# Expert retrieval on Trainium2: second gather ring 8 deep, gathers of the two tables alternating, coefficients in groups of four, next experts chosen behind the eighth dot product

### What does this kernel compute?

```python
D_MODEL, SEQ, DEPTH = 1024, 512, 2
PEER_HEADS, PEER_NKEYS, PEER_EXPERTS, PEER_QDIM, PEER_TOPK = 8, 128, 128 * 128, 128, 16

def peer_ffn(h, w_query, sub_keys, u_tab, v_tab):
    ...
        q = (hb @ w_query).reshape(bsz, PEER_BLOCK, PEER_HEADS, 2, half)
        s = jnp.einsum("bthpd,hpnd->bthpn", q, sub_keys).astype(jnp.float32)
        s1, i1 = lax.top_k(s[..., 0, :], PEER_TOPK)
        s2, i2 = lax.top_k(s[..., 1, :], PEER_TOPK)
        cand = (s1[..., :, None] + s2[..., None, :]).reshape(bsz, PEER_BLOCK, PEER_HEADS, ncand)
        cidx = (i1[..., :, None] * PEER_NKEYS + i2[..., None, :]).reshape(bsz, PEER_BLOCK, PEER_HEADS, ncand)
        top, pos = lax.top_k(cand, PEER_TOPK)
        eidx = jnp.take_along_axis(cidx, pos, axis=-1)
        gate = jax.nn.softmax(top, axis=-1)
        act = jax.nn.gelu(jnp.einsum("bthkd,btd->bthk", u_tab[eidx], hb).astype(jnp.float32))
        coef = (gate * act).astype(hb.dtype)
        return jnp.einsum("bthk,bthkd->btd", coef, v_tab[eidx])
```

### What was edited?

The v ring has 8 buffers instead of 16. POOL asks for four u blocks, then alternates u and v with v four ranks behind, and ends a step with four v blocks. The Gelu and the coefficients are computed in four groups of four ranks, each once its dot products are done (DVE forms a group's coefficients one dot product later, the last group's right behind rank 15), and the diagonals of a group follow its coefficients. The choice of the next step's experts stands behind the dot product of rank 7. DVE waits for the step's Exp and takes the reciprocal ahead of the step's first dot product. The choice still waits until all v matmuls of the step before are done. No arithmetic is left out.

```diff
--- before.py
+++ after.py
@@ -1536,7 +1536,11 @@
                 v.inc(nc.vector.tensor_tensor(xs, xs, K.ps[:, u, :], ALU.add))
 
 
-RING_U, RING_V = 8, 16
+RING_U, RING_V = 8, 8
+GROUP = 4
+GROUPS = PK // GROUP
+SELECT_AT = 7
+V_BEHIND = 4
 
 
 def select_experts(K, v, dve, sc, S, idx, gate):
@@ -1713,24 +1717,31 @@
 
             def body(c, turn, _, last):
                 lv = LoopSteps(K, dve)
+
+                def coefficients(par, q):
+                    cs = slice(q * GROUP, (q + 1) * GROUP)
+                    dve.wait_ge(K.gelu_done, turn * 2 * GROUPS + par * GROUPS + q + 1)
+                    nc.vector.scalar_tensor_tensor(coef[par][:, cs], gl[:, cs], rden, ex[par][:, cs],
+                                                   ALU.mult, ALU.mult).then_inc(K.coef_done, 1)
+
                 for par in range(2):
+                    dve.wait_ge(K.soft_done, turn * 2 + par + 1)
+                    lv.link(nc.vector.reciprocal(rden, den[par]))
                     for k in range(PK):
                         g = par * PK + k
 
                         dve.wait_ge(K.u_arrived[g % RING_U], (l * (NT * PAIRS) + turn) * (16 * 2 * PK // RING_U) + 16 * (g // RING_U + 1))
                         nc.vector.scalar_tensor_tensor(ub[g % RING_U], ub[g % RING_U], 1.0, row(h3, c),
                                                        ALU.mult, ALU.mult, accum_out=dots[:, k:k + 1]).then_inc(K.u_free, 1)
-
-                    dve.wait_ge(K.soft_done, turn * 2 + par + 1)
-                    lv.link(nc.vector.reciprocal(rden, den[par]))
-                    dve.wait_ge(K.gelu_done, turn * 2 + par + 1)
-                    nc.vector.scalar_tensor_tensor(coef[par], gl, rden, ex[par], ALU.mult, ALU.mult).then_inc(K.coef_done, 1)
-
-                    dve.wait_ge(K.v_free, turn * 2 * PK + RING_V + par * PK)
-                    dve.wait_ge(K.scored, turn * 2 + par + 2)
-                    lv.link(nc.vector.tensor_copy(sc, K.ps[:, 7 - par, 0:256]))
-                    select_experts(K, lv, dve, sc, S, idx[1 - par], gate[1 - par])
-                    nc.vector.tensor_scalar(negm[1 - par], gate[1 - par][:, 0:1], -1.0, None, ALU.mult).then_inc(K.selected, 1)
+                        if k == SELECT_AT:
+                            dve.wait_ge(K.v_free, turn * 2 * PK + RING_V + par * PK)
+                            dve.wait_ge(K.scored, turn * 2 + par + 2)
+                            lv.link(nc.vector.tensor_copy(sc, K.ps[:, 7 - par, 0:256]))
+                            select_experts(K, lv, dve, sc, S, idx[1 - par], gate[1 - par])
+                            nc.vector.tensor_scalar(negm[1 - par], gate[1 - par][:, 0:1], -1.0, None, ALU.mult).then_inc(K.selected, 1)
+                        if k % GROUP == 0 and k:
+                            coefficients(par, k // GROUP - 1)
+                    coefficients(par, GROUPS - 1)
                 lv.end_turn()
 
             over_turns(dve, body)
@@ -1740,20 +1751,22 @@
             with pool.Fori(0, NT * PAIRS) as turn:
                 for par in range(2):
                     pool.wait_ge(K.selected, turn * 2 + par + 1)
-                    for k in range(PK):
-                        g = par * PK + k
-                        pool.wait_ge(K.u_free, turn * 2 * PK + g + 1)
-                        pool.sem_inc(K.tick, 1)
-                        pool.indirect_dma_start(ub[g % RING_U], None, K.dram["peer_u"],
-                                                bass.IndirectOffsetOnAxis(idx[par][:, k:k + 1], 0)
-                                                ).then_inc(K.u_arrived[g % RING_U], 16)
-                    for k in range(PK):
-                        g = par * PK + k
-                        pool.wait_ge(K.v_free, turn * 2 * PK + g + 1)
-                        pool.sem_inc(K.tick, 1)
-                        pool.indirect_dma_start(vb[g % RING_V], None, K.dram["peer_v"],
-                                                bass.IndirectOffsetOnAxis(idx[par][:, k:k + 1], 0)
-                                                ).then_inc(K.v_arrived[g % RING_V], 16)
+                    for k in range(PK + V_BEHIND):
+                        if k < PK:
+                            g = par * PK + k
+                            pool.wait_ge(K.u_free, turn * 2 * PK + g + 1)
+                            pool.sem_inc(K.tick, 1)
+                            pool.indirect_dma_start(ub[g % RING_U], None, K.dram["peer_u"],
+                                                    bass.IndirectOffsetOnAxis(idx[par][:, k:k + 1], 0)
+                                                    ).then_inc(K.u_arrived[g % RING_U], 16)
+                        if k >= V_BEHIND:
+                            j = k - V_BEHIND
+                            g = par * PK + j
+                            pool.wait_ge(K.v_free, turn * 2 * PK + g + 1)
+                            pool.sem_inc(K.tick, 1)
+                            pool.indirect_dma_start(vb[g % RING_V], None, K.dram["peer_v"],
+                                                    bass.IndirectOffsetOnAxis(idx[par][:, j:j + 1], 0)
+                                                    ).then_inc(K.v_arrived[g % RING_V], 16)
 
         @block.scalar
         def _(act):
@@ -1779,11 +1792,13 @@
                     step = turn * 2 + par
                     act.wait_ge(K.selected, step + 1)
                     nc.scalar.activation(ex[par], gate[par], ACT.Exp, bias=negm[par], accum_out=den[par]).then_inc(K.soft_done, 1)
-                    act.wait_ge(K.u_free, turn * 2 * PK + RING_U + (par + 1) * PK)
-                    nc.scalar.activation(gl, dots, ACT.Gelu_apprx_tanh).then_inc(K.gelu_done, 1)
-                    act.wait_ge(K.coef_done, step + 1)
                     for k in range(PK):
                         g = par * PK + k
+                        if k % GROUP == 0:
+                            cs = slice(k, k + GROUP)
+                            act.wait_ge(K.u_free, turn * 2 * PK + RING_U + g + GROUP)
+                            nc.scalar.activation(gl[:, cs], dots[:, cs], ACT.Gelu_apprx_tanh).then_inc(K.gelu_done, 1)
+                            act.wait_ge(K.coef_done, turn * 2 * GROUPS + g // GROUP + 1)
                         act.wait_ge(K.v_free, turn * 2 * PK + RING_V + g - 3)
                         nc.scalar.activation(diag[k % 4], ident, ACT.Copy, scale=coef[par][:, k:k + 1]).then_inc(K.diag_done, 1)
                         if last and par == 0 and k == at_query - 2:
```

### What did one profiled run look like?

One profiled execution on the slowest core, in us unless ns is written; L12 is line 12 of the kernel. 1 busy time (PEld: TensorE's weight loads), 2 busy tenths in 40 slices (PEclk: granted clock), 3 DMA queues, 4 the chain that ended last, 5 costly groups with the idle time before them and its releaser, 6 DMA issues. The chain is left out here.

```text
span 4023.5 us, 40343 instructions
## 1 busy us (share of the span) xinstructions
PE 3170.5 (79%) x10524; PEld 1743.6 (43%) x10524; DVE 2566.6 (64%) x6022; ACT 1044.5 (26%) x2258; POOL 2011.4 (50%) x2052
## 2 busy tenths in 40 slices
PE   7988775787878787887889787758787877878787
PEld 5648453333334333333355484533343333334333
DVE  1755735677676767677527457356767677776765
ACT  2341222222222222222223413222222222222222
POOL 0000002777777777777600000037777777777775
PEclk9988887888988888888999888878888898889888
DMA  3100122999999999999821001239999999999998
GB/s 128 53 0 1 42 105 91 408 407 408 407 404 409 409 407 409 409 409 407 356 98 46 1 1 42 105 138 408 409 409 409 402 409 409 407 407 409 407 408 330
DMA packets 312005, 1138.90 MB, mean 283 GB/s; under 512 B 33520, under 2 KB 39664, under 8 KB 308720
## 3 DMA queue, kind: packets, MB, share of 16 engines
q0 software_dynamic: 294912, 1073.87, 67.2%
q1 hardware_dynamic: 17008, 63.92, 4.3%
HBM read 1135.56 MB, written 2.10 MB: 283 GB/s over the span
## 5 line engine op out<-in xcount | busy, mean ns | idle before, releaser
L1830 PE MATMUL ps<-arena 128*128 128x512 f32 x4096 | 1948.9, 631 | 594.1 <-ACT arena L1788 594.1
L1747 POOL DMA_INDIRECT arena<-in_peer_u,arena x1024 | 1030.9, 1007 | 1670.2 <-issue 977.7
L1721 DVE SCALAR_TENSOR_TENSOR arena<-arena 128x1024 f32<-128x1024 f32 x1024 | 1253.5, 1226 | 675.8 <-DMA arena<-in_peer_u,arena 630.7
L1830 PEld LDWEIGHTS ps<-arena 128*128 128x128 f32 x4096 | 815.1, 203 | 1614.9 <-issue 1573.9
L1754 POOL DMA_INDIRECT arena<-in_peer_v,arena x1024 | 980.3, 957 | 312.4 <-issue 291.4
L1788 ACT ACTIVATE arena<-arena 128x128 f32<-128x128 f32 x1024 | 391.2, 400 | 1180.6 <-PE ps L1830 1151.0
L420 PE MATMUL ps<-arena 128*128 128x512 f32 x448 | 196.8, 596 | 4.4 <-PEq L223 4.4
L1783 ACT ACTIVATE arena<-arena 128x16 f32<-128x16 f32 x64 | 13.9, 218 | 698.0 <-DVE arena L1721 698.0
L423 PE MATMUL ps<-arena 128*128 128x212 f32 (+3 forms) x768 | 165.5, 371 | 0.0
L423 PEld LDWEIGHTS ps<-arena 128*128 128x128 f32 x768 | 142.9, 190 | 21.7 <-issue 5.1
L1653 PEld LDWEIGHTS ps<-arena 128*128 128x128 f32 x1088 | 135.0, 196 | 34.2 <-issue 34.1
(11 more groups left out here) (367 smaller groups left out, 3048.5 us busy)
## 6 DMA issues: line engine op xcount, KB each, us to landing
arena<-in_w_in SPq DMA_DIRECT2D x18, 1024.0 KB, 4.7
arena<-in_peer_u,arena POOLq DMA_INDIRECT x1024, 6.6
arena<-in_peer_v,arena POOLq DMA_INDIRECT x1024, 6.7
arena<-in_w_out SPq DMA_DIRECT2D x2, 4096.0 KB, 13.4
arena<-in_peer_wq SPq DMA_DIRECT2D x2, 4096.0 KB, 13.6
arena<-in_w_in SPq DMA_DIRECT2D x4, 848.0 KB, 9.7
arena<-in_w_in SPq DMA_DIRECT2D x2, 1120.0 KB, 5.1
arena<-in_w_in SPq DMA_DIRECT2D x2, 1040.0 KB, 5.5
```

What stands on the lines that cost most here:

```text
L1721: nc.vector.scalar_tensor_tensor(ub[g % RING_U], ub[g % RING_U], 1.0, row(h3, c), ALU.mult, ALU.mult, accum_out=dots[:, k:k + 1]).then_inc ...
L1747: pool.indirect_dma_start(ub[g % RING_U], None, K.dram["peer_u"], bass.IndirectOffsetOnAxis(idx[par][:, k:k + 1], 0)).then_inc(K.u_arrived ...
L1830: done = nc.tensor.matmul(K.ps[:, n, :], diag[k % 4], vb[g % RING_V][:, n * 512:(n + 1) * 512], start=False, stop=True, skip_group_check=True)
```

### How fast was the old version?

| | |
|---|---|
| median of 3 runs | 4037.16 us (4031.67 to 4039.43) |
| span of the profiled execution | 4023.5 us |
| busy: PE, DVE, POOL, ACT | 79%, 64%, 50%, 26% |
| q0 (the gathers): packets, MB, share of 16 engines | 294912, 1073.87, 67.2% |
| GB/s in the slices of the expert stages | 407 to 409 |
| GB/s in the slices of the other stages | 0 to 138 |
| v matmuls L1830: count, busy, mean of one | 4096, 1948.9 us, 631 ns |
| dot products L1721: count, busy, mean of one | 1024, 1253.5 us, 1226 ns |
| idle of DVE before L1721, most of it on the u gather | 675.8 us |
| u gather, v gather: us from issue to landing | 6.6, 6.7 |

### What was expected?

The prediction took a loop through the Exp, 43.1 us a step against the DMA floor of 41.1, as the bound: 126 us over 62 steps, 48 at tile boundaries, about 8 for staging copies; 4037 + 182 = 4220 us, range 4100 to 4290.

### Faster or slower?

The edit cost 9.5% of the run time.

The changed kernel takes 4418.51 us (median of 3 runs, 4403.51 to 4430.2) against 4037.16 us: slower by 9.5%, ratio 1.0951 with a 95% interval of 1.0918 to 1.0984. The prediction had the direction, but its 4220 us and its upper bound of 4290 us were too low.

The account below looks back on a forecast made before the run.

Parts of the forecast that it names:

- the floor: Expert stages: 16 saturated DMA engines at 407 GB/s gather a step's 32 blocks in 41.1 us; the change cannot lower this.
- the edges: The only places to win, such as some 14 us at each layer's end where PE works off the last blocks.
- The layer's end: Shorter tail of 4 to 7 us per layer in the faster case; start and end of a layer about cancel.
- PE's slow start: In the step's loop: PE leaves an idle stretch, its first 20 matmuls take 10.5 instead of 8.8 us, adding 1.7 us.
- the loop through the Exp: Inside a step: choice, coefficients, PE, diagonal 15, next Exp, eight dot products; 43.1 us against 41.1, 126 us over 62 steps.
- the loss of slack: Before, PE may lag a whole 16-deep ring behind the dot products, so DVE, ACT and PE hide under the gathers.
- late gathers: If PE or late gathers lengthen the loop further, the time passes 4280 us; no size of their own.
- Tile ends: At tile boundaries ACT copies x out ahead of the Exp, which starts 8.1 us later; six times, 48 us.

### Why was the prediction right in direction and wrong in the loop and the size?

**The main cause.** The v ring of 8 closes a loop through POOL's order. With the ring alone put back to 16 the changed kernel took 4248 us instead of 4418, 4.2 of the 9.5 points and more than either other cause gives alone; the kernel before with nothing but its ring cut to 8 took 4524 instead of 4038. POOL issues gathers in program order, so when it waits for the buffer of v block 15, which only the matmuls of block 7 free, the next step's u gathers wait with it, and behind them the choice of experts and the next coefficients. In the changed kernel that loop is 13.4 us (coefficients to v block 15), 15.8 (to the u gather of rank 7), 5.7 (until its dot product), 1.15 and 11.4 (choice, next dot product, coefficients): 47.5 us a step, where the gathers alone need 41.1.

**Right: the floor.** The prediction took the DMA engines, full at 407 GB/s, for the limit and said that the change could win only at the edges. The layer's end did get 7.4 us shorter (last gather to end of span 22.8 instead of 30.2 us), and no variant came below the kernel before. It left out that POOL was about as full there: 773 gathers of 0.98 us and 0.30 us between two are 989 of 1000 us. What speaks for the DMA engines is that no slice of the stages moves more than 409 GB/s, though POOL issues an undisturbed gather every 1.24 us, which would be an estimated 423; no run here separates the two for certain.

**Right in size, but not the loop that binds: the Exp.** The prediction added up 43.1 us a step for coefficients, PE, Exp, eight dot products and the choice. The trace of the changed kernel has 21.8 us from coefficients 4 to 7 to the reciprocal behind the Exp (3420.39 to 3442.16), 10.1 for the eight dot products and a coefficient group without the waits for late u blocks, and 11.4 for the choice, the ninth dot product and the coefficients: 43.3. But three u blocks came late in between, and the dot products of ranks 5, 6 and 7 waited 0.50, 1.32 and 2.38 us: 47.5. That the sum came so near is in part luck, as it has 1.7 us for PE's slow start where the changed kernel, at a granted clock of 0.50 behind 9.15 us of idle PE, shows about 2.9. Moving the Exp wait behind the fifth dot product took only 90 us away, although DVE spent 579 us in that wait: 418 us of it came back as waiting for u blocks. With the ring back at 16 it took 120 us away (4248 to 4128), mostly because gathers were held up less (1.080 to 1.036 us on POOL).

**The step that failed.** The prediction let the loop through the Exp set the step, 43.1 us. It treated the shorter ring only as the loss of slack, and gave late gathers one half sentence and no price. So it left two things out of the sum, and the steps lasted 47.8 us. First, the loop through the ring, 47.5 us; its pieces were in the trace of the kernel before (1.72 us for a v block on PE, 1.24 us for a gather on POOL, 10.2 us for a choice). Second, the hold-up of gathers by dot products: one that starts just behind the start of a dot product occupies POOL for 1.98 us instead of 0.94. Before, a gather occupies POOL 0.98 us on average (756.16 us for 773 gathers), in the changed kernel 1.10 (734.00 for 666): 32 times 0.12 is 4 us a step. With a tiny multiply between the dot products, pure added work, the changed kernel fell from 4418 to 4329 us.

**The hold-up is a cause of its own.** With ring 16 and the Exp wait moved both loops are open, and the kernel still took 4128 us: POOL needed 1.036 + 0.30 us for each gather, 42.8 us a step, and was the limit. The multiply between the dot products made it 0.986 us, and the time 4049 us, 0.3% above the kernel before. So what remained was not the alternating order of the gathers. The Trainium skill, on the page "SBUF — State Buffer" in the section "Who interferes with whom", says that a VectorE instruction with two SBUF inputs contends with a GpSimd instruction that reads SBUF. In the section "Summary: rules for kernel authors" of the same page, the Trainium skill says that the one issued second waits until the first is done. The traces agree for gathers started inside a dot product, which has two SBUF inputs (1.98 instead of 0.94 us on POOL). They differ the other way round: 699 dot products of the changed kernel start while a gather is under way, and they last 1.22 us on average, the others 1.23. That it is a shared port which the gathers wait for, no run here shows.

**Tile ends.** The prediction put 8.1 us on each of six tile ends, as ACT copies x out ahead of the Exp. In the changed kernel the two steps around a tile end of the second layer last 50.7 and 49.4 us where their neighbours last 47: about 6 us. Right in kind, slightly large.

**What the pieces sum to.** The loss is 9.5% of the kernel before. Putting back the ring leaves 5.3%, moving the Exp wait as well 2.4%, spacing the dot products as well 0.3%. The shares depend on the order, since the causes overlap: moving the Exp wait alone leaves 7.3%, spacing the dot products alone 7.4%.

### What carries over to other kernels?

When a ring gets shorter, follow the queue that fills it: list what the issuing engine asks for behind the request that now waits, and close the loop from there to the consumer that frees the buffer. Take the longest of such loops against the bandwidth floor; the longest wait in a profile (here 579 us for the Exp) need not be the one whose removal pays, because another chain may end just behind it. And look at the issuing engine's own rate: POOL needs 32 times 1.24 = 39.7 of the 41.1 us of a step, so by these numbers about 1.4 us of hold-up a step are free. What went beyond was paid in full where POOL never waited: 42.8 us of gathers and pauses, steps of 42.9, in the kernel with ring 16 and the moved Exp wait.

### What did the runs show of the hardware?

- A gather of 128 rows of 4 KB that nothing holds up occupies POOL for 0.94 us, with 0.30 us between two, at 350 GB/s as at 407. One that starts 0.1 to 1.0 us inside a dot product ends some 0.81 us behind the end of that dot product; the longest lasted 1.99 us. Dot products every 1.15 us hold up gather after gather; with an instruction of 0.15 us between them the mean fell from 1.10 to 0.98 us.
- After 9.15 us without work PE ran at a granted clock of 0.50: its first v block took 3.6 us, later ones 1.72 at 1.00. In every step PE idled there, 9.0 us on average, ahead of the very blocks that free the ring.
- Extra work on DVE made the kernel faster twice: 4418 to 4329 us and 4128 to 4049 us.
- The mean busy share of the DMA engines hides lost bandwidth: 0.95 at 350 GB/s in the changed kernel against 1.02 at 407 before. The GB/s column shows the loss of 14%, the share only 7%.
- The median time from issue to landing does not tell a hungry queue from a full one: 6.3 us for u in the changed kernel at 350 GB/s, 6.6 before at 407, 11.6 at 405 in the kernel with ring 16, moved Exp wait and spaced dot products.
